# Routing of a two-layer trunk with a mixture of experts: router products tile by tile, wider routing operations, position arithmetic in the expert loop, first rows in other banks

## What was changed

1. TensorE's order in the cross-attention's loop: the router products of tile t-1 now stand ahead of the transposes of tile t, and a wait on the copies of older tiles goes.
2. VectorE's routing: two operations of each maximum search become one; the masks come ahead of the gates; the rank and one-hot operations of the two choices are done for both at once.
3. The arithmetic of `pos_list` and `pos_y` moves from ahead of the first expert to behind step 15 of the expert loop. The copies of the memory's values move behind the first two weight halves, and the load queue waits for `over_ready` in place of `pos_ready`.
4. The second half of the first expert's rows is transposed into bank 7, not bank 6, at once behind the first half; ScalarE does weight half 2 ahead of the rows.

```diff
-                    step(scale_(onehot, onehot, -4.0, 4.0))
-                    step(tt(onehot, onehot, iota4[:, None, :].broadcast_to([P, T, 4]), ALU.add))
+                    step(nc.vector.scalar_tensor_tensor(onehot, onehot, -4.0, iota4_up[:, None, :].broadcast_to([P, T, 4]),
+                                                        ALU.mult, ALU.add))
...
                 done(dve, tt(e2, m2, m1, ALU.subtract), r_max)
+                for n, o in enumerate((o1, o2)):
+                    step(tt(wide_[...], og[...], o[...]))
+                    if n == 0:
+                        step(nc.vector.tensor_copy(prod, wide_))
+                done(dve, tt(mask_b[:, :, :], prod, wide_, ALU.add), masks)
                 dve.wait_ge(*r_exp(l, 2))
                 step(nc.vector.tensor_reduce(pg, eg, AX.X, ALU.add))
...
-                for n, o in enumerate((o1, o2)):
...
-                done(dve, tt(mask_b[:, :, :], prod, wide_, ALU.add), masks)
                 dve.wait_ge(*ranks(l, 1))
...
-                for n, o in enumerate((prod, wide_)):
-                    step(tt(buf, o, rank))
-                    step(nc.vector.tensor_reduce(r_of[n], buf, AX.X, ALU.add))
-                    for t in range(T):
-                        step(scale_(hot[:, n, t, :], slot_b[:, :], r_of[n][:, t:t + 1], None, ALU.is_equal))
-                    step(scale_(ids_b[:, n, 0, :, :], o, lane[:, :]))
-                    done(dve, tt(ids_b[:, n, 1, :, :], o, tile_base[:, :, :]), hot_ready if n else dve_step)
+                step(tt(both_buf, both, rank[:, None, :, :].broadcast_to([P, 2, T, E])))
+                step(nc.vector.tensor_reduce(stat(216, 2 * T), both_buf, AX.X, ALU.add))
+                step(tt(hot.rearrange("p k t s -> p (k t) s"), slot_b[:, None, :].broadcast_to([P, 2 * T, P]),
+                        stat(216, 2 * T)[:, :, None].broadcast_to([P, 2 * T, P]), ALU.is_equal))
+                step(scale_(ids_b[:, :, 0, :, :], both, lane[:, :]))
+                done(dve, tt(ids_b[:, :, 1, :, :], both, tile_base[:, None, :, :].broadcast_to([P, 2, T, E])), hot_ready)
...
-                if l + 1 < DEPTH:
-                    memory_values(l + 1)
...
                 weights_low(0, 0, 0)
                 weights_low(0, 0, 1)
-                for n, o in enumerate((prod, wide_)):
-                    ... (positions)
+                if l + 1 < DEPTH:
+                    memory_values(l + 1)
...
                 rows_low(0, 0, 0)
+                rows_low(0, 0, 1, 7)
                 weights_low(0, 0, 2)
-                rows_low(0, 0, 1)
                 weights_low(0, 0, 3)
...
                 moe_step(0, 15, nx=False)
+                for n, o in enumerate((prod, wide_)):
+                    list_positions(n, o)
                 moe_step(0, 16, gu=False, nx=False)
```

On ScalarE, and on TensorE:

```diff
+                act.wait_ge(*lists_mm(l, 1))
+                weights_high(0, 0, 2)
                 rows_high(0, 0, 0)
-                weights_high(0, 0, 2)
-                rows_high(0, 0, 1)
+                rows_high(0, 0, 1, 7)
                 weights_high(0, 0, 3)
...
-                    t = i - 4
-                    if 0 <= t < T:
-                        if t >= 2:
-                            pe.wait_ge(*norm_act["ffn"](l, t - 1))
-                            pe.wait_ge(*norm_dve["ffn"](l, t - 1))
-                        norm_tile(l, "ffn", t, ((2, 3), (6, 7))[t % 2])
                     t = i - 5
                     if 0 <= t < T:
                         ... (router products of tile t)
+                    t = i - 4
+                    if 0 <= t < T:
+                        norm_tile(l, "ffn", t, ((2, 3), (6, 7))[t % 2])
...
                     if xt:
-                        pe.wait_ge(*xg_lo(l, 2 * i + 3))
-                        rows_half((a + 1) % 2, 1).then_inc(xg_tp.sem, 1)
+                        if a >= 0:
+                            pe.wait_ge(*xg_lo(l, 2 * i + 3))
+                        rows_half((a + 1) % 2, 1, 6 if a >= 0 else 7).then_inc(xg_tp.sem, 1)
```

More of the change, by code:

```diff
@@ L151, in trunk @@
         iota4 = sb("iota4", [P, 4])
+        iota4_up = sb("iota4_up", [P, 4])
         iotaE = sb("iotaE", [P, E])
@@ L458, in _ @@
                 load(p, piece(p), down_v[E - 1])
-                sp.wait_ge(*pos_ready(l, 1))
+                sp.wait_ge(*over_ready(l, 1))
                 more = sp.value_load(over[0:1, 0:1], min_val=0, max_val=1)
@@ L498, in _ @@
             const(nc.gpsimd.iota(iota4[:, :], pattern=[[1, 4]], base=0, channel_multiplier=0,
+                                 allow_small_or_imprecise_dtypes=True))
+            const(nc.gpsimd.iota(iota4_up[:, :], pattern=[[1, 4]], base=4, channel_multiplier=0,
                                  allow_small_or_imprecise_dtypes=True))
@@ L870, in weights_high, with rows_high @@
                     nc.scalar.activation(hi, w, ACT.Copy).then_inc(e_hi.sem, 1)
-                def rows_high(k, a, half):
+                def rows_high(k, a, half, b=6):
                     act.wait_ge(*xg_tp(l, 2 * (2 * k + a) + half + 1))
-                    nc.scalar.activation(xgT_r[:, a % 2, 0, 512 * half:512 * half + 512], bank[6][:, :], ACT.Copy).then_inc(xg_hi.sem, 1)
+                    nc.scalar.activation(xgT_r[:, a % 2, 0, 512 * half:512 * half + 512], bank[b][:, :], ACT.Copy).then_inc(xg_hi.sem, 1)
                 act.wait_ge(*xn_stored(l, 1))
@@ L1325, in _ @@
                 done(dve, tt(e2, m2, m1, ALU.subtract), r_max)
+                for n, o in enumerate((o1, o2)):
+                    step(tt(wide_[:, :, :].rearrange("p t (g j) -> p t g j", g=G), og[:, :, :, None].broadcast_to([P, T, G, G]),
+                            o[:, :, None, :].broadcast_to([P, T, G, G])))
+                    if n == 0:
+                        step(nc.vector.tensor_copy(prod, wide_))
+                done(dve, tt(mask_b[:, :, :], prod, wide_, ALU.add), masks)
                 dve.wait_ge(*r_exp(l, 2))
@@ L1346, in _ @@
                 r_of = (stat(216, T), stat(220, T))
-                for n, o in enumerate((prod, wide_)):
-                    step(tt(buf, o, rank))
-                    step(nc.vector.tensor_reduce(r_of[n], buf, AX.X, ALU.add))
-                    for t in range(T):
-                        step(scale_(hot[:, n, t, :], slot_b[:, :], r_of[n][:, t:t + 1], None, ALU.is_equal))
-                    step(scale_(ids_b[:, n, 0, :, :], o, lane[:, :]))
-                    done(dve, tt(ids_b[:, n, 1, :, :], o, tile_base[:, :, :]), hot_ready if n else dve_step)
+                both = cut(rt, R_PR, 2, T, E)
+                both_buf = cut(rt, 384, 2, T, E)
+                step(tt(both_buf, both, rank[:, None, :, :].broadcast_to([P, 2, T, E])))
[4 more added lines that the diff above has]
+                done(dve, tt(ids_b[:, :, 1, :, :], both, tile_base[:, None, :, :].broadcast_to([P, 2, T, E])), hot_ready)
                 dve.wait_ge(*lists_mm(l, 1))
@@ L1366, in weights_low, with rows_low, list_positions @@
                     tt(lo, w, hi.bitcast(F32), ALU.subtract).then_inc(e_lo.sem, 1)
-                def rows_low(k, a, half):
+                def rows_low(k, a, half, b=6):
                     dve.wait_ge(*xg_hi(l, 2 * (2 * k + a) + half + 1))
                     r = slice(512 * half, 512 * half + 512)
-                    tt(xgT_r[:, a % 2, 1, r], bank[6][:, :], xgT_r[:, a % 2, 0, r].bitcast(F32), ALU.subtract).then_inc(xg_lo.sem, 1)
-                weights_low(0, 0, 0)
-                weights_low(0, 0, 1)
-                for n, o in enumerate((prod, wide_)):
+                    tt(xgT_r[:, a % 2, 1, r], bank[b][:, :], xgT_r[:, a % 2, 0, r].bitcast(F32), ALU.subtract).then_inc(xg_lo.sem, 1)
+                def list_positions(n, o):
                     rs = r_of[n]
@@ L1387, in _ @@
                     done(dve, tt(pos_y.rearrange("p (t k) -> p k t", k=2)[:, n, :], py, big, ALU.add), pos_ready if n else dve_step)
+                weights_low(0, 0, 0)
+                weights_low(0, 0, 1)
+                if l + 1 < DEPTH:
+                    memory_values(l + 1)
                 def moe_step(k, a, gu=True, nx=True):
@@ L1790, in _, with rows_half @@
                     pe.wait_ge(*v_out(l + 1, 2))
-                def rows_half(slot, half):
+                def rows_half(slot, half, b=6):
                     for q in range(4):
-                        ins = nc.tensor.transpose(bank[6][:, q * P:(q + 1) * P], xg[:, slot, 4 * half + q::C], ident[:, :])
+                        ins = nc.tensor.transpose(bank[b][:, q * P:(q + 1) * P], xg[:, slot, 4 * half + q::C], ident[:, :])
                     return ins
```

## The computation

```python
def hierarchical_moe(h, w_group, b_group, w_router, b_router, w_gate, w_up, w_down):
    gl = (h @ w_group) + b_group                       # (512, 4)
    gp = jax.nn.softmax(gl, axis=-1)
    _, gidx = lax.top_k(gl, 1)
    p_group = jnp.take_along_axis(gp, gidx, axis=-1)
    el = ((h @ w_router) + b_router).reshape(B, S, 4, 4)
    el_sel = ...                                       # the 4 logits of the chosen group
    ev, eidx = lax.top_k(el_sel, 2)
    w_sel = jax.nn.softmax(ev, axis=-1) * p_group
    expert_ids = gidx * 4 + eidx
    gates = jnp.sum(jax.nn.one_hot(expert_ids, 16) * w_sel[..., None], axis=2)
    y = jnp.zeros_like(h)
    for e in range(16):
        act = jax.nn.silu(h @ w_gate[e]) * (h @ w_up[e])
        y = y + gates[..., e:e + 1] * (act @ w_down[e])
    return y
```

## The kernel as it stood

| what | value |
|---|---|
| time, median of 3 runs (lowest to highest) | 1523.71 us (1522.62 to 1523.75) |
| the profiled execution: its time, its span | 1525.68 us, 1524.1 us |
| busy share of the span: TensorE, VectorE, ScalarE, GpSimd | 86%, 65%, 52%, 9% |
| the chain that ended last: TensorE, VectorE, ScalarE | 78%, 12%, 4% |
| bytes moved, mean rate | 298.99 MB, 196 GB/s |

### One profiled run, no edit

The page is one execution under the profiler, slowest core; times in us unless marked ns, Lnnn a source line. Parts: engine busy times, 40 slices in busy tenths (PEclk is TensorE's granted clock), DMA queues, the critical chain, the costliest instruction groups (busy, mean ns, idle before and its releaser), DMA issues.

```text
span 1524.1 us, 17494 instructions
## 1 busy us (share of the span) xinstructions
PE 1315.0 (86%) x6228; PEld 1059.2 (70%) x6228; DVE 988.0 (65%) x1406; ACT 790.9 (52%) x1095; POOL 142.4 (9%) x137
## 2 busy tenths in 40 slices
PE   4999888797879999999669998978885799999990
PEld 3788655586667888888558885547764588888870
DVE  4535358723667888888573445684345788988865
ACT  3342346413425888788543224542342588888852
POOL 1000012200010000010130001220000101000002
PEclk8999988798979999999879995888996799999995
DMA  8432000104157999999673200000215599999925
GB/s 281 159 116 78 28 1 1 42 28 194 55 195 259 403 413 410 418 414 368 206 220 111 83 28 1 1 0 14 111 56 223 194 392 415 413 410 415 398 101 193
DMA packets 53136, 298.99 MB, mean 196 GB/s; under 512 B 8880, under 2 KB 11984, under 8 KB 39504
## 3 DMA queue, kind: packets, MB, share of 16 engines
q1 hardware_dynamic: 32192, 243.28, 40.7%
q0 software_dynamic: 9232, 33.98, 6.2%
q10 hardware_dynamic: 11648, 20.91, 3.6%
HBM read 274.03 MB, written 24.12 MB: 196 GB/s over the span
## 4 chain that ended last, share of the span: by engine, by line
PE 78%; DVE 12%; ACT 4%; issue 3%; POOL 1%; DMA 1%; ACTq 1%; POOLq 0%; DVEq 0%
PE bank L1461 68%; PE bank L1636 3%; DVE st L967 2%; PE bank L1795 2%; PE bank L1848 1%; PE bank L1474 1%; DVE ring_r L967 1%; DVE st L964 1%; DVE X L1446 1%; POOL work L515 1%; PE bank L1716 1%; PE bank L1660 1%; DVE hT L964 1%; DVE X L967 1%; PE bank L1626 1%
## 5 line engine op out<-in xcount | busy, mean ns | idle before, releaser
L1461 PE MATMUL bank<-ring_r,split_r 128*128 128x512 f32 (+1 forms) x2112 | 594.0, 384 | 4.0 <-DVE split_r L995 4.0
L1461 PE MATMUL bank<-split_r 128*128 128x512 f32 x1536 | 499.7, 400 | 12.8 <-DVE split_r L967 12.8
L967 DVE TENSOR_TENSOR ring_r<-ring,split_r 128x2048 fp32r<-128x2048 f32 x192 | 433.8, 2287 | 57.9 <-ACT split_r L870 57.4
L1461 PEld LDWEIGHTS bank<-ring_r,split_r 128*128 128x128 f32 x2112 | 387.7, 191 | 80.4 <-issue 3.2
L870 ACT ACTIVATE split_r<-ring 128x2048 fp32r<-128x2048 f32 x192 | 366.4, 1917 | 112.5 <-PE bank L1461 86.8
L1461 PEld LDWEIGHTS bank<-split_r 128*128 128x128 f32 x1536 | 293.5, 191 | 75.2 <-DVE split_r L967 14.4
L967 DVE TENSOR_TENSOR ring_r<-ring,ring_r 128x2048 fp32r<-128x2048 f32 (+1 forms) x28 | 59.9, 2140 | 118.8 <-ACT ring_r L683 118.7
L683 ACT ACTIVATE ring_r<-ring 128x2048 fp32r<-128x2048 f32 (+1 forms) x32 | 57.9, 1808 | 125.7 <-PE bank L1461 110.4
L573 POOL DMA_INDIRECT work<-xn_dram,lists x32 | 53.8, 1680 | 474.1 <-PE bank L1795 429.5
L967 DVE TENSOR_TENSOR split_r<-bank,split_r 128x512 fp32r<-128x512 f32 x112 | 74.6, 687 | 26.6 <-ACT split_r L875 17.7
L1461 PE MATMUL bank<-work 64*128 64x128 f32 (+3 forms) x128 | 58.6, 542 | 15.9 <-ACT work L754 12.0
(11 more groups left out here) (230 smaller groups left out, 1439.2 us busy)
## 6 DMA issues: line engine op xcount, KB each, us to landing
ring<-in_w_gate SPq DMA_DIRECT2D x32, 2048.0 KB, 9.9
ring<-in_w_up SPq DMA_DIRECT2D x32, 2048.0 KB, 9.3
ring<-in_w_down SPq DMA_DIRECT2D x32, 2048.0 KB, 10.1
ring<-in_w_in SPq DMA_DIRECT2D x10, 2048.0 KB, 9.6
y_dram<-work ACTq DMA_DIRECT2D x32, 512.0 KB, 10.4
ring<-in_w_out SPq DMA_DIRECT2D x4, 2048.0 KB, 8.6
xn_dram<-xn POOLq DMA_DIRECT2D x2, 2048.0 KB, 13.1
X<-in_x SPq DMA_DIRECT2D x4, 512.0 KB, 7.7
```

The lines of the kernel that those rows point to most:

```text
L967: return nc.vector.tensor_tensor(o, a, b, op)
L1461: return nc.tensor.matmul(o, w, v, start=first, stop=last)
```

## Timing with the edit

New time over old: 0.9974, so close to no change.

The changed kernel took 1519.69 us against 1523.71 us before, each a median of eleven runs: a ratio of 0.9974, with a 95% interval from 0.9964 to 0.9985. That is 4.0 us less, between 2.3 and 5.5 us. In a second comparison the medians were 1518.49 and 1525.42 us and the ratio 0.9962 (0.9946 to 0.9979). Single runs of one kernel lie up to 10 us apart, more than the change is worth, so the traces are read stretch by stretch.

What follows compares the result with a forecast made beforehand. Routing alone was taken to set the pace where the change acts, with TensorE idle until the first expert's rows are ready; 5.5 + 4.8 - 3.0 = 7.3 us less gives 1516.4 us, 8 times in 10 between 1511.5 and 1520.5 us.

Steps and rivals of the forecast that it cites:

- the price of the router order: Router in each layer: tile 2's products wait for VectorE's copy, so last transposes and tile 3's products come 1.6 us later.
- The gain ahead of the loop: Between router and expert loop: first products start 5.5 us earlier in layer 1 and 4.8 us in layer 0.
- the lists come no earlier: Layer 0's routing: memory products sit between the steps, so lists gain nothing; layer 1's come about 2 us earlier.
- the wider rank and one-hot operations: VectorE's routing: doing both choices at once saves about 2 us of a 4.5 us stretch.
- The position arithmetic at the end of the loop: Ahead of the last activation split: 3.4 us of arithmetic into 1.94 us of VectorE idle time loses 1.5 us a layer.
- The rival: Expert loop: weight loads, not TensorE, set the pace, the earlier start is waited away, 1526.7 us; chance of slower 0.04.

## Afterwards

### Why the prediction was right or wrong

The prediction was 1516.4 us, 7.3 us less, with a range from 1511.5 to 1520.5 us. The direction and the range held; the gain was smaller, 4.0 us (2.3 to 5.5 us) in the first comparison, and one term was mis-sized by almost half.

**Main cause.** The kernel is faster because the first expert products start sooner after the router. From the first routing operation to the first product, layer 1 took 25.6 us before and 18.3 us after, and layer 0 29.4 us before and 22.5 us after, about 14 us in both. Two parts earn it, each shown alone on the kernel before. The new handling of the first rows alone (position arithmetic moved away, second row half through another bank) gave 1517.72 us beside 1525.42 us. The wider routing operations alone gave 1517.52 us beside 1524.37 us. The rest, the new router order, gives about half of it back: in the traces the stretches of the three parts alone are 7.1 and 5.4 us shorter and 6.4 us longer.

**The step that failed: the price of the router order.** The prediction saw that tile 2's router products would wait for VectorE's copy and delay the last transposes, and put it at 1.6 us a layer. Undone in the changed kernel (1510.98 us in place of 1518.49 us beside it), this order was worth 3.0 us in layer 1 and 2.6 to 3.2 us in layer 0 of the traces; put alone into the kernel before, it made that kernel slower, 1529.39 us beside 1524.37 us. From the scaling of the last tile to the logits it costs 1.8 us in each layer, close to the forecast. The missing part lies elsewhere. In layer 1 the first tile's router products now wait 0.88 us for their copy, and the eight cross-output products that follow soon after took 5.30 us at a mean granted clock of 0.68 in place of 3.68 us at 1.00. They feed the last tile's residual and norm, so another 1.2 us reaches the router. All four traces with the new order show this, none of the four with the old. That the pause itself lowers the clock is not shown: in layer 0 the same pause came before full-speed products in three of the four traces. There the memory's key products behind the router paid, 9.47 us at a granted clock of 0.75 in place of 8.71 us at 0.81. The prediction counted waits and took the rate of the products as given.

The clock has two levels in these rows: 512-column expert products start 0.43 us apart at a granted clock of 0.5 (1.2 GHz) and 0.23 us apart at 1.0 (2.4 GHz). The Trainium skill, "TensorE: Matmul & The Clock Gate", Part 1, describes these two levels and start-to-start times of 426.7 and 215.7 ns for 512 columns, which these traces bear out within 0.02 us.

**The gain ahead of the loop** was sized well. The prediction had first products 5.5 and 4.8 us sooner with 1.6 us of router delay in each, so 13.5 us without it; the traces show 14.1 and 14.9 us from logits to first product, the 14.1 us after 0.8 us lost in layer 0's key products to the router order. In layer 1 the lists come 3.6 us sooner after the logits (10.1 us in place of 13.6 us), and the first product 3.7 us sooner after the lists (8.3 us in place of 12.0 us). In layer 0 the forecast that the lists come no earlier held only in the whole change: with the wider operations alone they came 41.8 us after the norm in place of 43.0 us, and the router order made that 44.4 us. The prediction had the wider rank and one-hot operations save about 2 us, and their stretch took 2.5 us in place of 4.4 us; in it, one operation over 1024 elements took 1.22 us where two groups of four took 1.12 us each. The Trainium skill, "VectorE: DVE Perf Modes", in the section on the TRN2 errata, says that an operation reading SBUF pays a fixed extra cost per instruction; the trace agrees that a part of the time is fixed, with 0.17 us for 16 float32 elements and 0.29 us for 128.

**The position arithmetic at the end of the loop** was forecast to cost 1.5 us a layer, because 3.4 us go into 1.94 us of idle time. TensorE's wait directly ahead of the last down products rose from 1.97 us to 3.36 us in each layer. With the arithmetic moved to an idle place early in the loop it was 1.97 us again, and the kernel took 1508.89 us, more of a gain than this wait explains.

**The rival**, that weight loads pace the expert loop and wait the early start away, did not come true: with the early start kept and the arithmetic moved out of the loop's end the loops took 285.8 and 285.5 us, against 286.4 and 286.3 us before. A start waited away would have made them longer.

**What the sum leaves.** Per trace the five stretches that the change touches are 6.6 and 6.4 us shorter, near the forecast of 7.3 us, and this is in part luck: the router order cost 5.6 to 6.2 us where 3.2 us were allowed, and a gain ahead of the loops about 1.5 us above the forecast and an end of the loops up to 0.6 us cheaper made up for most of it. The eleven-run medians differ by 4.0 us (2.3 to 5.5 us), the second comparison by 5.8 us by its ratio (3.2 to 8.2 us). The second agrees with the stretches; the first is a little below them. The likely place of the difference is code that the change does not touch: it took between 831.0 and 839.4 us in the eight traces. The mean granted clock is recorded for every run and goes broadly with the time: over the 19 runs of the changed kernel it is 0.917 in the shortest (1514.17 us) and 0.905 in the longest (1523.01 us). Which stretch made the first comparison smaller stays open, as only the profiled runs have a trace.

### What to carry to other kernels

Moving small products ahead of a wait is not free: look at what the engine runs next and at its granted clock there, since here the new order made later products 1.6 us longer in one layer and 0.8 us in the other. Arithmetic that nobody needs yet belongs into idle time that is at least as long as it is (3.4 us into 5.0 us, not into 1.9 us). When single runs of a kernel spread by more than a change is worth, cut the traces at the same events and add up the changed stretches: in two traces of one kernel the sums agreed to 0.2 us and the spans to 1.9 us. Single stretches still differed by up to 1.3 us, so a second trace is worth having.

### What the runs showed of the hardware

Code that no edit touches took different times in different kernels. The stretch of layer 1 between the expert loop and the norm ahead of the router took 388.1 to 393.5 us. Most of the difference goes with TensorE's clock. The windows of 10 us in the middle of layer 1's mixing stage (length, TensorE busy, granted clock, share of the DMA engines, GB/s), in the changed kernel:

```profile
927.73:937.73 10.00, 9.56 (x39) 0.66 0.00 1
937.73:947.73 10.00, 8.58 (x23) 0.50 0.00 0
947.73:957.73 10.00, 10.00 (x51) 0.81 0.01 2
```

The same place of the stage with the router order undone:

```profile
925.94:935.94 10.00, 8.34 (x47) 1.00 0.00 1
935.94:945.94 10.00, 7.97 (x24) 0.66 0.00 0
945.94:955.94 10.00, 10.00 (x57) 1.00 0.01 2
```

In the first the granted clock is 0.50 to 0.81 in these windows, in the second it is full for the first and the last of them, and the whole stage is 4.7 us shorter (from the first residual sum of layer 1 to the norm, 369.0 us in place of 373.7 us). The kernel with the position arithmetic early shows the second picture too (370.0 us), and so does the kernel before with the new router order alone (369.8 us), although that profiled run is one of its slowest, at 1532.92 us: there the stretch from the start to the norm of layer 0 took 402.4 us at a mean granted clock of 0.90, where four other traces took 397.2 to 398.3 us at 0.93. The other five traces lie between 372.4 and 373.7 us in the stage. All runs of the two kernels with one part undone were between 1507.6 and 1512.0 us, which makes a chance of the one traced run unlikely for them. Whether the shifted start of the stage decides it was not tested, and stays open. So not all of the 7.5 and 9.6 us by which these two kernels beat the changed one is lost where the part that each undoes acts; the stretches there give 5.6 to 6.2 us for the router order and about 3 us for the arithmetic.
